# The conditioning's bias as one fp32r product of a high and a low part

**Profiler page.** One profiled execution on the slowest core, in us unless ns is written; L12 is line 12 of the kernel. 1 busy time (PEld: TensorE's weight loads), 2 busy tenths in 40 slices (PEclk: granted clock), 3 DMA queues, 4 the chain that ended last, 5 costly groups with the idle time before them and its releaser, 6 DMA issues.

```text
span 1701.9 us, 24840 instructions
## 1 busy us (share of the span) xinstructions
PE 1555.7 (91%) x9206; PEld 1034.7 (61%) x9207; DVE 760.2 (45%) x1236; ACT 555.3 (33%) x965; POOL 88.5 (5%) x109
## 2 busy tenths in 40 slices
PE   4798989999999799898878899999999989999795
PEld 1684567788888487467623577677566655655332
DVE  0483776433332655576610443333445534434225
ACT  0432454333332343361200333333244433334101
POOL 2010002200000011000100000000000000000002
PEclk8899999999999899999789999999999999999897
DMA  9245534944432623640999978887699999999992
GB/s 347 102 138 174 195 127 165 347 146 140 149 116 82 223 99 128 214 170 25 358 364 377 346 280 297 331 291 263 238 376 392 393 391 380 379 394 381 391 352 95
DMA packets 206624, 432.20 MB, mean 254 GB/s; under 512 B 11880, under 2 KB 52840, under 8 KB 206224
## 3 DMA queue, kind: packets, MB, share of 16 engines
q1 hardware_dynamic: 195712, 390.64, 63.3%
q0 software_dynamic: 7712, 29.05, 4.8%
q10 hardware_dynamic: 3056, 10.62, 1.8%
HBM read 409.55 MB, written 20.71 MB: 253 GB/s over the span
## 4 chain that ended last, share of the span: by engine, by line
issue 47%; PE 40%; DVE 6%; DMA 5%; ACT 2%; SPq 0%; POOL 0%; DVEq 0%; ACTq 0%; POOLq 0%
PE ps L2052 27%; PE ps L1984 3%; DMA small<-y_rows,row_at 2%; PE ps L2146 2%; DMA gu_ring<-in_w_ada 1%; PE ps L2111 1%; DMA d_ring<-in_w_ffn_down 1%; PE ps L2124 1%; PE ps L1987 1%; DVE gu_ring_parts L1320 1%; PE ps L1996 1%; PE ps L2008 1%; DVE smax L1412 1%; PE ps L2224 0%; PE ps L2598 0%
## 5 line engine op out<-in xcount | busy, mean ns | idle before, releaser
L2052 PE MATMUL ps<-d_ring_parts,scratch_parts 128*128 128x512 f32 (+1 forms) x444 | 171.8, 387 | 14.0 <-DVE hT_parts L1326 9.2
L2454 PE MATMUL ps<-ring,hT 128*64 128x512 f32 (+1 forms) x512 | 113.0, 585 | 19.1 <-issue 10.9
L2052 PE MATMUL ps<-gu_ring_parts,scratch_parts 128*128 128x512 f32 (+1 forms) x336 | 128.6, 383 | 0.0
L2052 PE MATMUL ps<-d_ring_parts,hT_parts 128*128 128x512 f32 (+1 forms) x312 | 119.2, 382 | 0.0
L2460 PE MATMUL ps<-ring,hT 128*32 128x256 f32 x1760 | 116.4, 382 | 3.0 <-issue 1.5
L1873 DVE TENSOR_TENSOR cst<-cst,ps 128x256 f32<-128x256 f32 (+2 forms) x89 | 32.7, 368 | 193.0 <-ACT cst L1159 193.0
L1184 ACT ACTIVATE qkv_parts<-ring 128x1024 fp32r<-128x1024 f32 x102 | 103.1, 1050 | 13.1 <-issue 13.1
L2052 PEld LDWEIGHTS ps<-d_ring_parts,scratch_parts 128*128 128x128 f32 x444 | 84.7, 191 | 32.2 <-issue 9.3
L2052 PE MATMUL ps<-gu_ring_parts,o_parts 128*128 128x512 f32 x264 | 103.3, 391 | 0.0
L1167 ACT ACTIVATE cst<-ps 128x128 f32<-128x128 f32 (+1 forms) x51 | 16.0, 315 | 235.3 <-PE ps L2476 225.9
L2454 PEld LDWEIGHTS ps<-ring,hT 128*64 128x64 f32 x512 | 36.1, 144 | 83.2 <-issue 68.4
(11 more groups left out here) (403 smaller groups left out, 3147.3 us busy)
## 6 DMA issues: line engine op xcount, KB each, us to landing
ring<-in_w_moe_gate SPq DMA_DIRECT2D x176, 512.0 KB, 10.4
ring<-in_w_moe_up SPq DMA_DIRECT2D x176, 512.0 KB, 11.3
ring<-in_w_moe_down SPq DMA_DIRECT2D x176, 512.0 KB, 10.0
gu_ring<-in_w_ada SPq DMA_DIRECT2D x48, 1024.0 KB, 7.4
gu_ring<-in_w_in SPq DMA_DIRECT2D x16, 1024.0 KB, 7.2
gu_ring<-in_w_ffn_gate SPq DMA_DIRECT2D x11, 1024.0 KB, 5.5
gu_ring<-in_w_ffn_up SPq DMA_DIRECT2D x11, 1024.0 KB, 8.1
d_ring<-in_w_ffn_down SPq DMA_DIRECT2D x11, 1024.0 KB, 10.0
```

The costliest lines, as they stand in the source:

```text
L2052: ins = pe.matmul(out, a, w, start=(start and n == 0), stop=(stop and n == 2))
L2454: ins = pe.matmul(ps[64 * j:64 * j + 64, bank, 0:2 * f].rearrange("p (a f) -> p a f", a=2), hT[:, kc, col:col + 64], wt[:, :, f * j:f * j ...
```

**Timings so far.**

| what | value |
|---|---|
| median of three runs | 1703.03 us |
| the profiled execution's own time | 1703.7 us |
| its span | 1701.9 us |
| mean granted TensorE clock | 0.957 of full speed |
| TensorE matmul (PE) busy | 1555.7 us, 91% of the span |
| VectorE (DVE) busy | 760.2 us, 45% |
| ScalarE (ACT) busy | 555.3 us, 33% |
| 24 bias products (48 instructions, line 1987) | first at 20.9 us, last at 760.5 us |

**Reference program.**

```python
def ada_modulation(cond, w_ada, b_ada):
    m = jax.nn.silu(cond) @ w_ada + b_ada
    return jnp.split(m[..., None, :], 6, axis=-1)
...
for l in range(DEPTH):
    p_sh1, p_sc1, p_g1, p_sh2, p_sc2, p_g2 = ada_modulation(c_ctx, w_ada[l], b_ada[l])
    s_sh1, s_sc1, s_g1, s_sh2, s_sc2, s_g2 = ada_modulation(c, w_ada[l], b_ada[l])
    hp = xp * (1 + p_sc1) + p_sh1
...
    xp = layer_norm(DEEPNORM_ALPHA * xp + p_g1 * mix_p, ln_gain[l, 0], ln_bias[l, 0])
...
    hp = xp * (1 + p_sc2) + p_sh2
    ffn_p = channel_mixer(...)   # dense SwiGLU in layer 0, top-2-of-8 experts in layer 1
```

**Modification.** The bias is held twice in `bada`, at partitions 0 to 11 and again at 32 to 43, by two loads. ScalarE copies both to fp32r in `bias_parts` (the free half of `squares`), and VectorE overwrites partitions 32 to 63 with what the rounding left out. The selector has a one for each of the two copies and is copied to fp32r too. The ninth product of a piece is then one fp32r product over 64 partitions, and it adds to output group 0 and not to group 3. The split is made at the start for layer 0 and late in the dense stage for layer 1.

```diff
--- before.py
+++ after.py
@@ -271,7 +271,7 @@
         c[k::CT, C_SEL + k * P:C_SEL + (k + 1) * P] = 1
         c[k::CT, C_PART + k] = 1
     for j in range(12):
-        c[j, C_PIECE + 2 * j:C_PIECE + 2 * j + 2] = 1
+        c[[j, 32 + j], C_PIECE + 2 * j:C_PIECE + 2 * j + 2] = 1
     e = np.arange(NE)
     c[:, C_ORDER:C_ORDER + NE] = e >= 1
     c[:, C_ORDER + NE:C_ORDER + 2 * NE] = e
@@ -406,6 +406,7 @@
         gate_late = sb("gate_late", [P, NT])
         sched = sb("sched", [P, 7 * TABLE], I32)
         squares, squares_parts = sb_two("squares", [P, 1024])
+        bias_parts = squares_parts[:, 512:1024]
 
 
         qT = scratch[:, 0:3072].rearrange("p (h t) -> p h t", h=8)
@@ -463,6 +464,8 @@
         first_loaded = sem("first_loaded")
         cond_loaded = sem("cond_loaded")
         bada_loaded = sem("bada_loaded")
+        bias_hi = sem("bias_hi")
+        bias_lo = sem("bias_lo")
         params_loaded = sem("params_loaded")
         ln_loaded = sem("ln_loaded")
         gu_landed = [sem(f"gu_landed{k}") for k in range(GU_SLOTS)]
@@ -802,12 +805,17 @@
                 pool.dma_start(dst[0], ln_gain[l, which].partition_broadcast(P)).then_inc(ln_loaded, 16)
                 pool.dma_start(dst[1], ln_bias[l, which].partition_broadcast(P)).then_inc(ln_loaded, 16)
 
+            def load_bias(l):
+
+                for r0 in (0, 32):
+                    pool.dma_start(bada[r0:r0 + 12, :], b_ada[l].rearrange("(j n) -> j n", n=512)).then_inc(bada_loaded, 16)
+
             pool.memset(cond[:, :, :], 0.0).then_inc(pads_cleared, 1)
             pool.memset(bada[:, :], 0.0).then_inc(pads_cleared, 1)
             pool.dma_start(cond_raw[:, 0, :], c_ctx.rearrange("(p k) -> p k", k=KD)).then_inc(cond_loaded, 16)
             pool.dma_start(cond_raw[:, 1, :], c[0].rearrange("(p k) -> p k", k=KD)).then_inc(cond_loaded, 16)
             pool.wait_ge(pads_cleared, 2)
-            pool.dma_start(bada[0:12, :], b_ada[0].rearrange("(j n) -> j n", n=512)).then_inc(bada_loaded, 16)
+            load_bias(0)
             pool.dma_start(cst[:, :], consts).then_inc(first_loaded, 16)
             pool.dma_start(x[:, 0, :], x_prompt[0]).then_inc(first_loaded, 16)
             pool.dma_start(x[:, 1:3, :], x_sample[0].rearrange("(i p) d -> p i d", p=P)).then_inc(first_loaded, 16)
@@ -831,7 +839,7 @@
                 pool.wait_ge(x_ready, 6 * l + 3)
                 if l == 0:
                     pool.wait_ge(ada_mm, 12)
-                    pool.dma_start(bada[0:12, :], b_ada[1].rearrange("(j n) -> j n", n=512)).then_inc(bada_loaded, 16)
+                    load_bias(1)
                     pool.wait_ge(ada_expanded, 16)
                     load_ln(0, 1)
                     load_params(1)
@@ -1037,8 +1045,18 @@
             act.wait_ge(cond_loaded, 32)
             act.wait_ge(pads_cleared, 2)
             act.activation(cond[:, :, 0:2], cond_raw[:, :, :].rearrange("p a k -> p k a"), ACT.Silu).then_inc(silu_done, 1)
+
+            def split_bias(l):
+
+                act.wait_ge(bada_loaded, 32 * l + 32)
+                if l == 0:
+                    act.wait_ge(first_loaded, 48)
+                    act.activation(cst_parts[0:64, C_PIECE:C_PIECE + 24], cst[0:64, C_PIECE:C_PIECE + 24], ACT.Copy)
+                act.activation(bias_parts[0:64, :], bada[0:64, :], ACT.Copy).then_inc(bias_hi, 1)
+
             for l in range(DEPTH):
                 if l == 0:
+                    split_bias(0)
                     for j in range(4):
                         copy_ada_row(l, j)
                 split_proj_weight(l, 0)
@@ -1098,6 +1116,8 @@
                             split_ffn_weight(q)
                         if s < DENSE:
                             silu(s, s, FC)
+                        if s == NT * (NCH - 2):
+                            split_bias(1)
                         if s == DENSE - 1:
                             copy_ada_row(1, 0)
                     for j in range(4):
@@ -1519,6 +1539,14 @@
 
             link(dve.memset(neg_half[:, :], -0.5))
             link(dve.memset(var_in[:, :], 1.0))
+
+            def bias_rest(l):
+
+                dve.wait_ge(bias_hi, l + 1)
+                dve.tensor_tensor(bias_parts[32:64, :], bada[32:64, :], bias_parts[32:64, :].bitcast(F32),
+                                  ALU.subtract).then_inc(bias_lo, 1)
+
+            bias_rest(0)
             dve.wait_ge(first_loaded, 48)
             for l in range(DEPTH):
                 if l == 0:
@@ -1593,6 +1621,8 @@
                             tile_rest(0, 2)
                         for q in parts_at(s):
                             weight_rest(*ffn_part(q))
+                        if s == NT * (NCH - 2):
+                            bias_rest(1)
                         if s == DENSE - 1:
                             dense_norm([0])
                         if s < DENSE:
@@ -1982,9 +2012,9 @@
                 for kc in chunks:
                     g = CT * (kc % 4)
                     pe.matmul(ps[g:g + CT, piece_bank(l, j), :], cond[:, kc, :], w[:, kc, :], start=(kc < 4),
-                              stop=(kc >= 4 and kc < KD - 1))
+                              stop=(kc > 4))
                 if chunks[-1] == KD - 1:
-                    pe.matmul(ps[3 * CT:3 * CT + 2, piece_bank(l, j), :], cst[:, C_PIECE + 2 * j:C_PIECE + 2 * j + 2], bada[:, :],
+                    pe.matmul(ps[0:2, piece_bank(l, j), :], cst_parts[0:64, C_PIECE + 2 * j:C_PIECE + 2 * j + 2], bias_parts[0:64, :],
                               start=False, stop=True).then_inc(ada_mm, 1)
 
             def ada_expand(l, k):
@@ -2184,7 +2214,7 @@
             for l in range(DEPTH):
                 k0 = first_gu[l]
                 if l == 0:
-                    pe.wait_ge(bada_loaded, 16)
+                    pe.wait_ge(bias_lo, 1)
                     for j in range(4):
                         ada_rows(l, j, k0 + j)
                         ada_expand(l, j)
@@ -2265,7 +2295,7 @@
                         if s < DENSE:
                             gate_up(s, 1)
                         if s == DENSE - 1:
-                            pe.wait_ge(bada_loaded, 32)
+                            pe.wait_ge(bias_lo, 2)
                             ada_rows(1, 0, first_gu[1])
                         if s == DENSE:
                             ada_expand(1, 0)
```

**Outcome.** About level: a run takes 0.44% less time than it did.

The changed kernel takes 1692.07 us (median of 8 runs, 1687.88 to 1698.1), beside 1700.98 us for the kernel before (8 runs, 1696.62 to 1705.19). The ratio of the times is 0.9956, with a 95% interval of 0.9936 to 0.9976: faster by 0.4%, some 7 to 9 us. The profiled execution took 1695.74 us, with a span of 1693.9 us. Single runs of either kernel lie 8 to 10 us apart, as much as the gain itself, so one pair of traces doesn't settle where the gain lies.

The account below looks back on a forecast made before the run. TensorE was taken to bound the kernel where the change acts. Gains of 9.4 (attention), 2.6 (four other pieces) and 2.5 us (start) made 14.5, less 2 for losses 12.5 us: 1690.5 us, range 1684 to 1698 us.

Parts of the forecast that it names:

- The gain of a piece: Bias product in TensorE's queue between attention products: one fp32r instruction for two f32 ones gives back about 0.65 us a piece.
- the 0.25 to 0.3 us forecast: New bias product on TensorE: 0.25 to 0.3 us, from dense-stage products at 0.21 us each plus a little for filling.
- one tenth had been taken off: Sixteen pieces in both attention stages: 10.4 us, counted as 9.4 us because PE has gaps, some of them waits for VectorE.
- For the 20 pieces the forecast had 12.0 us: Sixteen attention pieces give 9.4 us; four at the end of the dense stage and before layer 1 give 2.6 us.
- The start was forecast to save 2.5 us: First pieces of layer 0, at the low clock: pieces two to four save 0.65 to 1.4 us each, some 2.5 us.
- The delay: Before the first product: another load, a ScalarE copy, a tiny one and a subtraction for the split, about 2 us in all.
- the first piece would be done before the second one's weights land: Start: the first piece, 2 us later and over 1 us shorter, is still done by 25.76 us, when the second's weights land.
- Two microseconds were taken off for the clock: Whole kernel: 2 us off the summed gain of 14.5 us for losses to clock and weight loads, leaving 12.5 us.
- The shift was to carry through to the end: Experts' stage: it starts when layer 1's projection is done, so the earlier finish should carry through; 12.5 us after losses.

Follow-up runs that it names:

- 40 fewer: The change, but the first four pieces of layer 0 keep the f32 bias product and the split for layer 0 comes after them: 1683.58 us, ratio 0.9898 against before.

**Why the prediction was right, and which steps were off.**

The kernel was forecast to be faster by 12.5 us, to 1690.5 us, and became faster by 8.9 us by the medians, to 1692.07 us (ratio 0.9956, 0.9936 to 0.9976). That the time is so near is partly luck: the kernel before was taken at 1703.03 us by three runs and measures 1700.98 us by eight. The main cause is the one forecast: the bias product is shorter, and it stands in the queue of an engine that has almost nothing to wait for. In the attention, where most pieces are cut in halves, from the first weight product of the half with the bias to the next attention product, TensorE took 1.85 us with the two f32 instructions and takes 1.32 us with the one of fp32r. That is 0.53 us, 20 times behind the start, 10.6 us. From the first projection product to the begin of the experts' stage, five traces of kernels with the new product in these 20 pieces took 748.8 to 757.2 us, and three with the old one 761.8 to 763.8 us; the means are 8.7 us apart, which is the most direct reading of what the product is worth, and less than 10.6. That the gain isn't made by where the code lies is shown by the change with 48 idle instructions put back at the start of TensorE's program, which brought the old stops of the code back: it took 1690.83 us, ratio 0.9939, and so is faster than before by as much as the change is.

**The gain of a piece was put at about 0.65 us and is 0.53.** This term was mis-sized. The width was right: the next product starts 0.33 us after the new one, near the 0.25 to 0.3 us forecast. But the new product also begins 0.09 us later after the weight products (0.99 us after the first of the eight, not 0.90), which the sum didn't have. On the other hand nothing was lost to waits for VectorE, where one tenth had been taken off: in the second half of the attention, with the clock high in both kernels, four pieces gave 2.14 us, four times 0.53. For the 20 pieces the forecast had 12.0 us, and it is 10.6.

**The start was forecast to save 2.5 us, and it saved from 1 us to less than nothing.** The delay was sized about right: the first product began 2.6 to 2.7 us later, 0.9 us from the tokens landing later and 1.8 from splitting the bias into its high and low part, where 2 were forecast. The step that failed is that the first piece would be done before the second one's weights land at 25.8 us. In the first trace of the change TensorE began the second piece at 27.28 us, released by VectorE's copy and not by a load, because the products ran at the low clock, 1.2 GHz, all through (3.64 us for 16 weight instructions in each piece), and each later piece took 7.06 us to the next. The first projection product came 3.3 us late. In a second trace of the very same kernel the clock was high in the third piece (1.92 us for the 16 weight instructions, and not 3.64), the second piece did wait for its weights until 25.80 us, and that product came 1.0 us early. In these four pieces it had won 2.1 us, near the 2.5 forecast, but the next wait, for ScalarE, grew by 1.1 us. The Trainium skill's page "TensorE: Matmul & The Clock Gate" says in its part on the HAM clock gate that the number of products run at the low clock varies from run to run of one kernel. By that rule the start of any one trace is a draw, and these two traces, 4.4 us apart, agree. In the four traces of kernels in which the first product waits for the split, the first projection product came at 56.63 to 60.99 us, 59.0 in the mean, beside 57.67 in the one trace of before: more likely a small loss than the gain forecast. Moving the wait for the split behind the first weight products let the first begin at 18.34 us and brought the first projection product only 0.55 us before that of the second trace, so the wait for the split is cheap where the clock is high.

**Two microseconds were taken off for the clock.** In the attention of layer 1 one trace shows a cost of that kind: the granted clock was 0.89 there in the changed kernel and 0.96 before, and 0.4 us were won where eight pieces should give 4.2. In the second trace it was 3.2 us, with a clock of 0.92. Of the three other traces with the new product there, two have 0.4 us and one 3.2. All five traces with the new product have 0.88 to 0.94 in that stretch, and all three with the old one 0.96, which speaks for a denser queue drawing the clock down there. With so few traces, and a stretch whose products lie up to 10 us apart in them, it isn't shown.

**The shift was to carry through to the end.** It did: the first load of an expert's weights was issued at 809.24 us and not at 811.00, as the end of layer 1's projection came earlier. But it was overlaid by an effect that the forecast didn't have. TensorE's program became 48 instructions shorter, and stops at the entries of the experts' code changed with it. Before, there were two of 5 us from product to product. They were at 0.42 us with the program 8, 40 or 48 instructions shorter. With 48 fewer, new stops of 2.1 to 2.4 us stand six products later, and with 40 or 48 fewer there is one of 4.0 to 4.2 us near 1200 us. The two came back (4.94 and 4.95 us) when the 48 were put back. What these places are worth is read from the begin of the experts' stage to its last down product. That took 847.35 us before and 848.41 us with the 48 put back; 846.14, 849.62 and 846.68 us in the three traces of kernels with 48 fewer; 842.52 us with 40 fewer; 839.32 us with 8 fewer, where only the first four pieces had the new product; and 840.67 us in the kernel before with 248 idle instructions more. So the places of the code can give 5 to 8 us, and by the traces they gave the change next to nothing. The medians agree: with 8 fewer, the kernel reached the experts' stage 3 us late and was 6 us faster; with 248 more, it reached it 9.8 us late and was only 4.1 us slower. Between the change and the change with the 48 put back, the runs show no difference (1692.07 and 1690.83 us).

**What to carry to other kernels.**

An f32 product that stands among others on a busy TensorE is worth replacing by an fp32r one, even one of two columns: here the fp32r product with a result of 2 partitions took 0.33 us to the next start, and one with a result of 128 partitions and the same 512 columns took 0.23 us in the projection, so a small result makes no product cheap. Measure what it saves from the product before it to the product after it, not by its duration. And where a kernel jumps between blocks of code, compare a variant of equal program length before a gain of a few microseconds is believed: a kernel whose own change loses 3 us came out 6 us faster here with a program 8 instructions shorter. Nor is a stop worth its length. Where a stop of 5 us was gone, TensorE soon waited up to 5.75 us for weights. And take a second trace of the kernel before: the only one here was 5 us or more slower than all others in its last 35 us, at a place that no edit touched.

**What the runs showed of the hardware that was not expected.**

- Over the first 47 us of the first trace of the change the granted clock reads 1.00, while the 16 weight instructions take 3.64 us as at half clock. At the begin of a trace the durations of like products are the better reading: in the kernel before, where the view reads 0.83 from 17 to 47 us, they show both.
- One kernel's traces differ by up to 9 us at the same product (817.77 and 808.76 us for the begin of the experts' stage), 4.4 us of them at the first projection product, 2.4 more at the first attention product behind a piece (152.70 and 145.92 us), and 2.8 more in the attention of layer 1, where the granted clock was 0.89 and 0.92. That the clock makes all of it isn't shown.
